# Gate matrix on its way to memory: four stage buffers in place of two, three buffers of second one-hot rows in place of four

## What was changed

There are four stage buffers of 4 KB per partition instead of two, each with a semaphore of its own. They take the room of two of the four `hot2` buffers; `hot2` keeps two buffers beside them, and its third lies in a part of the activations (`acts1` for the first sixteen eights, `acts2` for the others). ScalarE therefore waits for the matmuls of the eights before it writes over that part, at step 12 of `u1` and at step 8 of `u2` (in place of step 13 of `u2`). A `hot2` buffer is written again after the eight three before it, in place of four.

```diff
--- before.py
+++ after.py
@@ -258,7 +258,7 @@
         half_in = sem("half_in")
 
         x_in, gain_in, ident_in, cols_in, const_in = sems("x_in"), sem("gain_in"), sem("ident_in"), sem("cols_in"), sem("const_in")
-        win_in, lru_w_in, subk_in, g_out = sem("win_in"), sems("lru_w_in"), sem("subk_in"), sems("g_out")
+        win_in, lru_w_in, subk_in, g_out = sem("win_in"), sems("lru_w_in"), sem("subk_in"), sems("g_out", 4)
         g_in, gf_in, dist_in, out_done = sem("g_in"), sem("gf_in"), sem("dist_in"), sem("out_done")
 
         act_step, dve_step, pool_step = sem("act_step"), sem("dve_step"), sem("pool_step")
@@ -392,11 +392,15 @@
         by_choice = at("by_choice", PH0 + 29 * KB, [P, 3, S])
 
         hot1 = [at(f"hot1_{i}", PH0 + 4 * i * KB, [P, 8, N_KEYS]) for i in range(4)]
-        hot2 = [at(f"hot2_{i}", SCR + (8 + 4 * i) * KB, [P, 8, N_KEYS]) for i in range(4)]
+        hot2 = [[at(f"hot2_{b}{i}", far if i == 2 else SCR + (16 + 4 * i) * KB, [P, 8, N_KEYS]) for i in range(3)]
+                for b, far in enumerate((PH0 + 60 * KB, PH0 + 24 * KB))]
 
         def hot1_of(i):
             return hot1[i % (2 if i < EIGHTS // 2 else 4)]
 
+        def hot2_of(i):
+            return hot2[i // (EIGHTS // 2)][i % 3]
+
         def hot1_freed(i):
 
             return 2 * (i - 1 if i < EIGHTS // 2 else max(i - 3, EIGHTS // 2))
@@ -404,7 +408,7 @@
         def count(who, i, value=True):
             return sum(w == value for w in who[:i + 1])
 
-        stage = [at(f"g_stage{i}", SCR + 4 * KB * i, [P, PARTS, 8, PT]) for i in range(2)]
+        stage = [at(f"g_stage{i}", SCR + 4 * KB * i, [P, PARTS, 8, PT]) for i in range(4)]
         gf_row = at("gf_row", PH0 + 16 * KB, [P, D])
         junk = [at(f"junk{i}", PH0 + 24 * KB + 2 * KB * i, [P, BANK]) for i in range(2)]
 
@@ -779,7 +783,7 @@
                             q = 2 * i + half
                             open_bank(side_bank(q), (stage_in, q + 1))
                             for k in range(4 * half, 4 * half + 4):
-                                last = e.matmul(psum[side_bank(q)][:, k % 4 * P:(k % 4 + 1) * P], hot2[i % 4][:, k, :],
+                                last = e.matmul(psum[side_bank(q)][:, k % 4 * P:(k % 4 + 1) * P], hot2_of(i)[:, k, :],
                                                 hot1_of(i)[:, k, :], start=True, stop=True)
                             last.then_inc(hot_mm, 1)
                     yield
@@ -1279,12 +1283,12 @@
                         e.activation(by_choice[:, :, b * P:(b + 1) * P], psum[4][:, 0:3 * P].rearrange("p (k q) -> p k q", q=P),
                                      ACT.Copy).then_inc(turn_in, 1)
                     for i in EIGHTS_AT.get(step, ()):
-                        if i >= 2:
-                            e.wait_ge(g_out[i % 2], 16 * (i // 2))
+                        if i >= 4:
+                            e.wait_ge(g_out[i % 4], 16 * (i // 4))
                         for q in (2 * i, 2 * i + 1):
                             at_t = q % 2 * 4
                             e.wait_ge(hot_mm, q + 1)
-                            e.activation(stage[i % 2][:, :, at_t:at_t + 4, :].rearrange("p a t j -> p t a j"),
+                            e.activation(stage[i % 4][:, :, at_t:at_t + 4, :].rearrange("p a t j -> p t a j"),
                                          psum[side_bank(q)][:].rearrange("p (t a j) -> p t a j", t=4, a=PARTS),
                                          ACT.Copy).then_inc(stage_in, 1)
                     for i in EIGHTS_AT.get(step + 1, ()):
@@ -1316,9 +1320,11 @@
                     ahead(f"u{p}", n)
                     if p == 1 and n == 0:
                         e.wait_ge(picked_in, 1)
+                    if p == 1 and n == 12:
+                        e.wait_ge(hot_mm, EIGHTS - 2)
                     if p == 2 and n == 0:
                         e.wait_ge(turn_in, 2)
-                    if p == 2 and n == 13:
+                    if p == 2 and n == 8:
                         e.wait_ge(hot_mm, 2 * EIGHTS)
                     half_of(acts[p % 3][:, n, :], f"u{p}", n).then_inc(half_in, 1)
                     if n % 4 == 3:
@@ -2066,9 +2072,9 @@
                         hot_rows(hot1_of(i)[:], 0, 8 * i, 8).then_inc(hot1_in, 1)
                     for i in soon:
                         if BY_VECTOR[i]:
-                            if i >= 4:
-                                e.wait_ge(hot_mm, 2 * (i - 3))
-                            hot_rows(hot2[i % 4][:], 1, 8 * i, 8).then_inc(hot2_dve, 1)
+                            if i >= 3:
+                                e.wait_ge(hot_mm, 2 * (i - 2))
+                            hot_rows(hot2_of(i)[:], 1, 8 * i, 8).then_inc(hot2_dve, 1)
                         if GATED_BY_VECTOR[i]:
                             e.wait_ge(hot1_in, i + 1)
                             e.tensor_tensor(hot1_of(i)[:], hot1_of(i)[:],
@@ -2435,10 +2441,10 @@
             for i in range(EIGHTS):
                 if not BY_VECTOR[i]:
                     e.wait_ge(turn_in, i // (EIGHTS // 2) + 1)
-                    if i >= 4:
-                        e.wait_ge(hot_mm, 2 * (i - 3))
+                    if i >= 3:
+                        e.wait_ge(hot_mm, 2 * (i - 2))
                     for k in range(8):
-                        hot = e.tensor_scalar(hot2[i % 4][:, k, :], row("iota"), by_choice[:, 1, 8 * i + k:8 * i + k + 1], None,
+                        hot = e.tensor_scalar(hot2_of(i)[:, k, :], row("iota"), by_choice[:, 1, 8 * i + k:8 * i + k + 1], None,
                                               ALU.is_equal)
                     hot.then_inc(hot2_pool, 1)
             for b in range(NB):
@@ -2510,8 +2516,8 @@
 
             def store_g(i):
                 e.wait_ge(stage_in, 2 * i + 2)
-                e.dma_start(G_dram[:, :, 8 * i:8 * i + 8, :].rearrange("a p t j -> p a t j"), stage[i % 2][:]
-                            ).then_inc(g_out[i % 2], 16)
+                e.dma_start(G_dram[:, :, 8 * i:8 * i + 8, :].rearrange("a p t j -> p a t j"), stage[i % 4][:]
+                            ).then_inc(g_out[i % 4], 16)
 
             stored = [0]
 
@@ -2520,8 +2526,8 @@
                     store_g(stored[0])
                     stored[0] += 1
                 if STORE_AT.get(step, 0) and stored[0] == EIGHTS:
-                    for s in range(2):
-                        e.wait_ge(g_out[s], 16 * (EIGHTS // 2))
+                    for s in range(4):
+                        e.wait_ge(g_out[s], 16 * (EIGHTS // 4))
                     load_g(0)
                     e.wait_ge(hot_mm, 2 * EIGHTS)
                     load_gain("g_mix_2")
```

## What the kernel has to compute

```python
def peer(x, ...):                                      # 256 tokens, 8 heads, 16384 experts
    ...
    v1, i1 = lax.top_k(s1, PEER_TOPK)                  # s1, s2: scores against 128 + 128 keys
    v2, i2 = lax.top_k(s2, PEER_TOPK)
    cand = (v1[..., :, None] + v2[..., None, :]).reshape(T, PEER_HEADS, PEER_TOPK * PEER_TOPK)
    ...
    sc, sel = lax.top_k(cand, PEER_TOPK)
    eidx = jnp.take_along_axis(cidx, sel, axis=-1)     # expert = i1 * 128 + i2
    gates = jax.nn.softmax(sc, axis=-1)
    ...
    act = jax.nn.gelu(jnp.einsum('cd,ced->ce', xc, u_emb[ic]))
    out = jnp.einsum('ce,ced->cd', gc * act, v_emb[ic])
```

## Baseline

| | |
|---|---|
| median of 3 runs | 3411.6 us (3409.96 to 3417.15) |
| profiled execution, own time | 3418.82 us |
| its span | 3417.0 us |
| TensorE busy (PE) | 3313.9 us, 97% |
| VectorE / ScalarE / GpSimd busy | 2051.6 / 1571.0 / 210.5 us |
| mean granted clock | 0.985 |
| building of G, first matmul to last store's issue | 502 to 801 us |

### Its profile

One profiled execution on the slowest core, in us unless ns is written; L12 is line 12 of the kernel. 1 busy time (PEld: TensorE's weight loads), 2 busy tenths in 40 slices (PEclk: granted clock), 3 DMA queues, 4 the chain that ended last, 5 costly groups with the idle time before them and its releaser, 6 DMA issues.

```text
span 3417.0 us, 41799 instructions
## 1 busy us (share of the span) xinstructions
PE 3313.9 (97%) x17540; PEld 2835.2 (83%) x17540; DVE 2051.6 (60%) x2227; ACT 1571.0 (46%) x1937; POOL 210.5 (6%) x208
## 2 busy tenths in 40 slices
PE   8999999977999999999999999999999999999999
PEld 7778988866788888888888887778898888888887
DVE  7866788844464555455566656556656555545554
ACT  6754446643343434444444454544544444434442
POOL 1000027360000000000000001000000000000000
PEclk9989999989999999999999999999999999999999
DMA  5434446645556565655566554434445455555554
GB/s 209 159 124 168 165 161 196 198 124 185 211 185 221 185 222 185 216 191 211 183 222 234 186 197 164 169 128 148 174 172 197 173 185 187 196 193 182 188 189 172
DMA packets 118570, 628.00 MB, mean 184 GB/s; under 512 B 9968, under 2 KB 43376, under 8 KB 45936
## 3 DMA queue, kind: packets, MB, share of 16 engines
q1 hardware_dynamic: 118384, 625.34, 52.2%
HBM read 606.43 MB, written 18.87 MB: 183 GB/s over the span
## 4 chain that ended last, share of the span: by engine, by line
PE 83%; DVE 7%; ACT 4%; DMA 3%; issue 2%; SPq 0%; POOL 0%; DVEq 0%; ACTq 0%
PE bank L558 25%; PE bank L499 14%; PE bank L501 14%; PE bank L500 14%; PE bank L559 12%; DVE w_lo L1607 3%; ACT w_hi L1004 2%; DMA expert_gates<-g_stage 2%; PE bank L566 1%; ACT hot L1295 1%; PE bank L669 1%; DVE hot L2046 1%; DMA w_raw<-in_u_cols 1%; PE bank L620 0%; DMA w_raw<-in_v_rows 0%
## 5 line engine op out<-in xcount | busy, mean ns | idle before, releaser
L1607 DVE TENSOR_TENSOR w_lo<-w_raw,w_hi 128x2048 fp32r<-128x2048 f32 (+1 forms) x552 | 1263.7, 2289 | 1013.9 <-ACT w_hi L1004 1013.8
L558 PE MATMUL bank<-h,w_hi 128*128 128x512 f32 x4224 | 1505.7, 401 | 16.6 <-DVE w_lo L1607 14.3
L1004 ACT ACTIVATE w_hi<-w_raw 128x2048 fp32r<-128x2048 f32 (+1 forms) x552 | 1053.5, 1909 | 675.7 <-PE bank L501 493.6
L559 PE MATMUL bank<-h,w_lo 128*128 128x256 f32 x4224 | 1188.5, 281 | 0.0
L558 PEld LDWEIGHTS bank<-h,w_hi 128*128 128x128 f32 x4224 | 798.2, 189 | 212.6 <-issue 13.6
L559 PEld LDWEIGHTS bank<-h,w_lo 128*128 128x128 f32 x4224 | 802.2, 190 | 0.5
L501 PE MATMUL bank<-w_hi,hid_lo 128*128 128x512 f32 x1376 | 535.8, 389 | 0.0
L499 PE MATMUL bank<-w_hi,hid_e 128*128 128x512 f32 x896 | 350.2, 391 | 9.5 <-DVE w_lo L1607 9.5
L500 PE MATMUL bank<-w_lo,hid_e 128*128 128x512 f32 x896 | 349.3, 390 | 0.0
L501 PEld LDWEIGHTS bank<-w_hi,hid_lo 128*128 128x128 f32 x1376 | 258.6, 188 | 53.8
L499 PEld LDWEIGHTS bank<-w_hi,hid_e 128*128 128x128 f32 x896 | 168.6, 188 | 46.2 <-issue 7.3
(11 more groups left out here) (314 smaller groups left out, 3319.2 us busy)
## 6 DMA issues: line engine op xcount, KB each, us to landing
w_raw<-in_u_cols SPq DMA_DIRECT2D x128, 1024.0 KB, 4.9
w_raw<-in_v_rows SPq DMA_DIRECT2D x128, 1024.0 KB, 4.8
w_raw<-in_w_gu SPq DMA_DIRECT2D x88, 1024.0 KB, 4.8
w_raw<-in_w_down SPq DMA_DIRECT2D x44, 1024.0 KB, 4.8
w_raw<-in_w_gate SPq DMA_DIRECT2D x40, 1024.0 KB, 4.8
w_raw<-in_w_dil SPq DMA_DIRECT2D x24, 1024.0 KB, 4.8
w_raw<-in_w_out SPq DMA_DIRECT2D x16, 1024.0 KB, 4.8
w_raw<-in_w_pq SPq DMA_DIRECT2D x16, 1024.0 KB, 4.8
```

The lines of the kernel that those rows point to most:

```text
L558: e.matmul(psum[g.bank[n]][:], hi[:, cut:cut + P], both, start=t == 0, stop=False)
L559: last = e.matmul(psum[g.bank[n]][:, 0:S], lo[:, cut:cut + P], a[:, t, 0, :], start=False, stop=t == g.tiles - 1)
L1004: e.activation(w_hi[i % N_SPLIT][:, 0:n], w_raw[i % N_RAW][:, 0:n], ACT.Copy).then_inc(w_hi_in, 1)
L1607: e.tensor_tensor(w_lo[s][:, 0:n], w_raw[i % N_RAW][:, 0:n], w_hi[s][:, 0:n].bitcast(F32), ALU.subtract).then_inc(w_lo_in, 1)
```

## Measured

The edit saved 1.3% of the run time.

The changed kernel takes 3371.8 us (median of four runs, 3366.19 to 3376.26) against 3414.4 us for the kernel before in the same rounds: 42.6 us less, ratio 0.9871 with a 95% interval of 0.9845 to 0.9897. The forecast was 3365.6 us, in a range of 3356 to 3384 us, counted from the 3411.6 us that the kernel before took in three runs; its fourth run moved that median to 3414.4 us.

The account below looks back on a forecast made before the run. The prediction took the loop around two stages, not TensorE, to bound the second half of building G. 7 x (16.5 - 9.5) = 49 us, less 4 for the start, plus 1 for the first half: 46 us, so 3365.6 us, range 3356 to 3384.

Parts of the forecast that it names:

- The main cause: Second half of building G: a loop of copy, store and copy over two stages, 16.7 us a step, sets the pace.
- I take 9.5 us a step: Second half of building G with four stages: each step paced by the loop before would take 9.5 us.
- TensorE's weight product of a step: Second half of building G: 16.7 - 5.8 - 5.3 = 5.6 us, with small matmuls 9.3 us of TensorE a step.
- Seven steps (33 to 39) are paced by the loop: Second half of building G: seven steps each fall from 16.5 to 9.5 us, 49 us gained.
- the allowance for GpSimd's late start: Start of the second half of building G: 4 us taken off the gain, as GpSimd begins late.
- GpSimd's time for an eight: Second half of building G: one-hot rows of an eight take 21.00 / 18 x 8 = 9.3 us beside VectorE.
- just suffices: One-hot rows: a third buffer for a fourth lets GpSimd start when the previous step's matmuls end, which is enough.
- The stall behind the last store: After the last store of building G: the wait for the loads of G and of the gains stays unchanged.
- The 1 us for the first half: First half of building G: 1 us gained, as stage waits are short and TensorE hardly stops.
- The way to the other side: Stores delay weight loads, raw buffers run dry every step: steps keep 16.5 us, longer stall, 3420 us; slower, chance 0.02.

## Afterwards

### Why the prediction was right, and where its terms missed

**The main cause is as forecast.** With two stages, ScalarE's copies of one step waited for the stores of the step before, in a loop of 16.5 us: the issue of the store 7.3 us after the last copy, 8.3 us until it landed, the copies again. In each turn TensorE idled about 5 us, and its granted clock then fell: from 715.50 to 720.50 us it was 0.50, and the 32 small matmuls took 6.3 us in place of 3.7. Four stages stretch the loop over two steps, and ScalarE's 60.0 us of waits for stores vanish. With two stages put back and the rest of the change kept, nothing of the gain was left (3416.3 against 3417.2 us). With three stages the step fell only to 15.5 us and the time to 3404.0 us, as the second eight of a step still waited for a store of the step before. With two stages, and stores issued in their own step, the time was 3367.5 us: the late issue was as much of the loop as the transfer.

**"I take 9.5 us a step" held on average.** The six steps behind step 33 took 57.9 us, 9.65 us each, against 99.0 us before. That is 41.1 us, nearly all of the 42.6 us gained.

**Part of that is luck.** The prediction took TensorE's weight product of a step as 16.7 - 5.8 - 5.3 = 5.6 us. The 5.8 us are the first 27 of the 32 small matmuls, and the 5.3 us are the pause ahead of that step's matmuls, not the one that closes it. These are all 32, and the pause behind them, in TensorE's own timeline of the kernel before:

```profile
690.05 5.40 PE L782 MATMUL bank<-hot,hot 128*128 128x128 f32 x32 [4.92 <-issue]
...
715.47 6.32 PE L782 MATMUL bank<-hot,hot 128*128 128x128 f32 x32 [5.34 <-ACT hot L1295]
732.19 6.48 PE L782 MATMUL bank<-hot,hot 128*128 128x128 f32 x32 [4.76 <-ACT hot L1295]
```

The step is 16.7 us from 715.47 to 732.19 us, and the product in it takes 16.7 - 6.3 - 4.8 = 5.6 us: the two errors cancel. In the fast steps TensorE needed 9.1 us (see below), of which 5.4 us are the product.

**"Seven steps (33 to 39) are paced by the loop" is the step that failed.** Only six gained. Step 33 took 16.6 us before and 16.4 us after. The loop did close it in the kernel before: its copies began when stores landed, at 694.55 and 696.03 us (ScalarE's row puts the first of these waits down to the matmuls, but those of that bank were done at 692.1 us). Yet its small matmuls, behind a pause of TensorE of 4.9 us (the row at 690.05 us above), ended at 695.46 us, only 0.6 us before the last store landed. The change took the stores' wait away and left the matmuls', and the pause ahead of these was a wait for GpSimd's one-hot rows: with all of these rows of the second half made by VectorE the same step took 8.7 us (its gates from 681.92 to 690.65 us). The count put in 7.0 us too much, and the allowance for GpSimd's late start gave back only 4: of the 46 us forecast, this makes 3 too many. The sum also reckoned with 16.5 us a step where its own rows gave 16.7; 16.5 us is the mean of the six.

**GpSimd's time for an eight was mis-sized.** The prediction had 21.00 / 18 x 8 = 9.3 us, but the 18 instructions of that window count two that its ends cut. Sixteen whole ones fill it but for 0.2 us, which makes 10.4 us for eight:

```profile
676.12 20.80 POOL L2441 TENSOR_SCALAR hot<-rows,by_choice 128x128 f32<-128x128 f32 x16
```

In the changed kernel four eights took 43.24 us, 10.8 us each:

```profile
705.65 43.24 POOL L2447 TENSOR_SCALAR hot<-rows,by_choice 128x128 f32<-128x128 f32 x32 [4.31 <-PE bank L786]
```

VectorE was busy for 31.8 of these 43.2 us (0.74), for 14.5 of the 21.0 us of the window (0.69), and in the old loop for 5.1 of the 8.35 us that one eight took (0.61, from 719.42 us). With the same kind of work on VectorE, an eight took 10.8, 10.4 and 8.35 us: the busier VectorE, the slower GpSimd. It fell behind TensorE's 9.1 us a step and cost the 2.1 us pause at step 38. With all its second-half rows given to VectorE the time was 3363.2 us, 0.9839 of the kernel before in place of 0.9871 (the intervals touch, but in the traces the last step's small matmuls come 9.9 us sooner after those of step 32); the small matmuls of all eight steps then came 9.1 to 9.2 us apart, so 9.1 us is what the rest needs. The prediction held that the third buffer in place of the fourth "just suffices"; with four buffers (two stages, stores issued in their own step) the pauses before the small matmuls of steps 33 and 38 were the same (5.03 and 2.11 us, against 5.03 and 2.12 us), so at this pace the fourth buffer would not have helped.

**The stall behind the last store stayed**, as forecast: 26.4 us before, 26.7 us after, on ScalarE's clock. **The 1 us for the first half** is not shown: from the first small matmul to those of step 32 it was 172.6 us in the changed kernel and 173.7 us in the kernel before, but 173.3 us both with two stages put back and with four stages and VectorE making the second-half rows.

**The way to the other side did not come.** It was that the stores would delay the weight loads until TensorE had none to work on. In the six fast steps ScalarE waited for matmuls and twice for VectorE, and never for weights, though the DMA engines' share rose from 0.43 to 0.67. These are the windows of the six steps, before and after (stretch, us, busy of PE, PEld, DVE, ACT, POOL, clock, DMA share, GB/s):

```profile
697.02:796.05 99.03, 75.71 (x428) 69.23 (x427) 38.81 (x32) 41.46 (x87) 37.91 (x39) 0.84 0.43 128
```

```profile
696.89:754.77 57.88, 55.77 (x390) 51.32 (x389) 38.91 (x32) 42.67 (x87) 47.70 (x40) 1.00 0.67 191
```

VectorE does the same 39 us of work in both, in 58 us in place of 99; GpSimd's busy time in the stretch rises from 37.9 us for 39 instructions to 47.7 us for 40.

### What to carry to other kernels

Where a buffer is filled, stored and filled again, add up the whole loop from the trace: the wait before the issue counts like the transfer. More buffers pay in full only when they let the whole loop span one more step (here four in place of two gave 43 us, three only 13), and moving the issue ahead of an unrelated wait can give the same without memory. Before counting the steps that a fix will free, look in each for the engine that would end its wait next. When a helper's time is taken from a window, count whole instructions, as the window also counts those that its ends cut; and set beside it how busy the engine is that slows the helper, in that window and in the faster loop to come.

### What the runs showed of the hardware

GpSimd's rows slow down while VectorE subtracts or compares two tiles. With VectorE idle (697 to 701 us of the kernel after) one instruction took 598 ns; with VectorE at work (677 to 679 us) it took 2643 ns. These are the groups of the two stretches (line, engine, operation, count, busy us, mean ns):

```profile
L2447 POOL TENSOR_SCALAR hot<-rows,by_choice 128x128 f32<-128x128 f32 x8 | 4.6, 598 | 0.0
```

```profile
L2447 POOL TENSOR_SCALAR hot<-rows,by_choice 128x128 f32<-128x128 f32 x1 | 2.6, 2643 | 0.0
...
L1613 DVE TENSOR_TENSOR w_lo<-w_raw,w_hi 128x2048 fp32r<-128x2048 f32 x1 | 2.3, 2292 | 0.8 <-ACT w_hi L1008 0.8
```

The slow instruction is about as long as the 2.3 us subtraction beside it and a short one together. The Trainium skill, page "SBUF — State Buffer", section "Who interferes with whom", says that a VectorE instruction with two inputs in SBUF contends with a GpSimd instruction that reads SBUF; the trace agrees, with 2643 against 598 ns, as the subtraction reads both its inputs there.

VectorE being busy is not enough to slow GpSimd. In the kernel before, VectorE mostly searched for maxima and their indices between 551.85 and 556.05 us; it was busy for 3.85 of these 4.20 us, and GpSimd still made seven rows in them, 0.60 us each (the window's columns as above):

```profile
551.85:556.05 4.20, 4.20 (x26) 3.68 (x25) 3.85 (x17) 2.20 (x3) 4.20 (x7) 1.00 0.79 230
```

TensorE's granted clock fell after a pause of 5.0 us: in the kernel after it was 0.50, the level of 1.2 GHz, right behind the pause of step 33, and the 32 small matmuls took 6.18 us in place of 3.73 us. After the pause of 2.1 us at step 38 it stayed at 1.00, and they took 3.81 us. The windows of the two sets of matmuls:

```profile
690.20:695.00 4.80, 4.80 (x22) 4.80 (x23) 1.03 (x1) 1.19 (x2) 4.80 (x8) 0.50 1.02 314
...
740.60:744.40 3.80, 3.78 (x33) 3.80 (x34) 3.77 (x4) 1.79 (x3) 3.80 (x2) 1.00 0.88 224
```

In the kernel with eight 18 taken from GpSimd, a pause of 2.13 us at step 34 was followed by matmuls of 5.37 us, with a mean granted clock of 0.67 over their first 4.9 us; a pause of 4.64 us at step 38 was followed by matmuls of 6.01 us, at 0.53 over their first 4.9 us. The length of the pause alone, as the profile shows it, does not tell whether the clock falls; what else decides it was not tried.
